# Query heads in pairs on half the array, latent scores from rounded parts, and a selection threshold searched two bits a step

## What was changed

- Index and sparse attention: the keys aren't padded with zeros any more. Two heads of 64 features lie on partitions 0 to 63 and 64 to 127, and their matmuls alternate; the value products of the two alternate too, into the two halves of the output partitions. The 16 halo rows of sparse attention are taken out of the row of items and go first.
- Latent scores: query and key are split into a rounded part and a rest of type fp32r, and an item takes four fp32r products instead of two of fp32. The rotary parts are put together by a matmul with a table of zeros and ones.
- Keys and queries: the latent query's projection, norm and the index weights go first; keys are transposed and stored two tiles at a time; the memsets of the zero halves go.
- Selection: the first step tests the sign, 15 steps test three candidates each (two by Sign on ScalarE, one by a count on VectorE), and the last step tests one bit. The halo's 64 copies test different candidates, and a matmul with a table of zeros and ones adds the flags of one token; five such rounds of 6 bits stand between a sign test and a last bit. The halo's threshold is finished between the steps 12 to 16.

```diff
     k.c_kv = add("kv", kb=56)
+    k.c_cqw = add("cqw", after=k.c_out[1])
     k.c_aq = add("aq", after=k.c_out[1])
-    k.c_iq = add("iq", after=k.c_out[1])
-    k.c_cqw = add("cqw")
+    k.c_iq = add("iq")
...
+    k.q_rope, k.qa_hi, k.qa_lo = (p("latent_rope_q_parts", [96, 8, OWN], 77.75, F32R), p("latent_q_on_rank_hi", [P, 8, OWN], 184, F32R),
+                                  p("latent_q_on_rank_lo", [P, 8, OWN], 216.25, F32R))
...
-    jobs = [(k.c_aq, b, aqT) for b in range(4)] + [(k.c_iq, b, iqT) for b in range(4)] + [(k.c_cqw, b, cqT) for b in range(2)]
+    jobs = [(k.c_cqw, b, cqT) for b in range(2)] + [(k.c_aq, b, aqT) for b in range(4)] + [(k.c_iq, b, iqT) for b in range(4)]
...
+                for i in (2 * n, 2 * n + 1):
+                    tr(banks[:, ik, (i % 2) * P:(i % 2 + 1) * P], ik2[:, i, :])
+                    ins = tr(banks[:, ik, (2 + i % 2) * P:(3 + i % 2) * P], kv[:, i, C_CKV:C_CKV + P])
+                ins.then_inc(turned, 1)
+                for i in (2 * n, 2 * n + 1):
+                    ins = tr(banks[0:96, kr, (i % 2) * P:(i % 2 + 1) * P], kr3[:, i, :])
+                ins.then_inc(turned, 1)
+                for i in (2 * n, 2 * n + 1):
+                    for g in range(2):
+                        ins = tr(banks[:, ak, ((i % 2) * 2 + g) * P:((i % 2) * 2 + g + 1) * P], ak4[:, i, g * P:(g + 1) * P])
...
+            for g in range(4):
+                if g == 0:
+                    pe.wait_ge(late, 3)
+                if g == 2:
+                    pe.wait_ge(by_act, 9)
+                    pe.wait_ge(by_dve, 9)
+                for e in range(2):
+                    rows = slice(64 * e, 64 * e + 64)
+                    ins = nc.tensor.matmul(banks[:, ON_RANK_BANKS[2 * (g // 2) + e], (g % 2) * OWN:(g % 2 + 1) * OWN],
+                                           wukT[rows, g, :], qn[rows, g, :], start=True, stop=True)
+                    if g % 2:
+                        ins.then_inc(qa_mm, 1)
+            pe.wait_ge(by_act, 12)
+            pe.wait_ge(by_dve, 12)
+            for r in range(2):
...
+            def keys(n):
+                tok = slice(2 * n * P, (2 * n + 2) * P)
+                _, ik, kr = KEY_BANKS[n % 2]
+                dve.wait_ge(by_act, 3 * n + 1)
+                V.tensor_copy(k.ikT[:, tok], banks[:, ik, 0:2 * P]).then_inc(by_dve, 1)
+                V.tensor_tensor(k.ckv_lo[:, tok], banks[:, ik, 2 * P:4 * P], k.ckv_hi[:, tok], ALU.subtract).then_inc(by_dve, 1)
+                dve.wait_ge(by_act, 3 * n + 2)
+                V.tensor_tensor(k.k_rope[32:64, tok], banks[32:64, kr, 0:2 * P], k.k_rope[32:64, tok], ALU.subtract).then_inc(by_dve, 1)
+
...
+            def head_pair(g):
+
+                if g == 1:
+                    pe.wait_ge(halo_sum, 2)
+                elif g > 1:
+                    pe.wait_ge(relu, 2 * g - 2)
+                for cols in halves:
+                    for h in (2 * g, 2 * g + 1):
+                        rows = slice(64 * (h % 2), 64 * (h % 2) + 64)
+                        ins = nc.tensor.matmul(pair(h)[:, cols], k.iqT[rows, g, HALO:OWN], k.ikT[rows, cols], start=True, stop=True)
+                        if cols.start:
+                            ins.then_inc(mm, 1)
+
...
+OWN_SHIFTS = tuple(range(29, 0, -2))
+HALO_SHIFTS = (25, 19, 13, 7, 1)
...
-            return [(k.qa[:, n, own_t], k.ckvT), (k.qf[:, n, own_t], k.kr_pad)]
-        return [(k.qaz[:, :], k.ckvT), (k.qrz[:, :], k.kr_pad)]
+            hi, lo, rope = k.qa_hi[:, n, own_t], k.qa_lo[:, n, own_t], k.q_rope[:, n, own_t]
+        else:
+            hi, lo, rope = k.qaz_hi[:, :], k.qaz_lo[:, :], k.qrz[:, :]
+        return [(hi, k.ckv_hi), (hi, k.ckv_lo), (lo, k.ckv_hi), (rope, k.k_rope)]
...
-    N, BITS = att.N, 32
-
-    logits_at = [0, 1] + [4 + (13 * n) // 4 for n in range(N - 2)]
-    shares_at = [bit + 1 for bit in logits_at]
-    stored_at = [bit + 2 for bit in logits_at]
+    N, STEPS = att.N, 2 + len(OWN_SHIFTS)
+    LAST = STEPS - 1
+
+    logits_at = [0] + [2 * n - 1 for n in range(1, N)]
+    shares_at = [step + 1 for step in logits_at]
+    stored_at = [step + 2 for step in logits_at]
+    halo_sign_at = {0: 0, 1: 1, 3: 2, 5: 3, 7: 4, 9: 5, 11: 6}
...
+            def own_signs(step):
+                act.wait_ge(tried, step)
+                for c in (0, 2):
+                    act.wait_ge(signs, sign_number["own", step, c] - 1)
+                    nc.scalar.activation(junk_act[:, :], k.isc[:, 0, :], ACT.Sign, scale=-1.0, bias=cand.bitcast(F32)[:, c:c + 1],
+                                         accum_out=below[:, c:c + 1]).then_inc(signs, 1)
+
+            def halo_sign(n):
+                act.wait_ge(halo_tried, n + 1)
+                if n:
+                    act.wait_ge(signs, sign_number["halo", n] - 1)
+                nc.scalar.activation(junk_act[:, :], k.isc[:, 1, :], ACT.Sign, scale=-1.0, bias=halo_cand.bitcast(F32),
+                                     accum_out=halo_below).then_inc(signs, 1)
...
+            def count(n, threshold):
+                if n >= 2:
+                    dve.wait_ge(counted, n - 1)
+                V.tensor_scalar(junk[:, n % 2, :], k.isc[:, 0, :], threshold, 0.0, ALU.is_lt, ALU.add, accum_out=below[:, 1:2]).then_inc(counted, 1)
...
+            def halo_update(n):
+                dve.wait_ge(halo_summed, n)
+                V.tensor_scalar(halo_bits, halo_sum, float(1 << HALO_SHIFTS[n - 1]), None, ALU.mult).then_inc(halo_read, 1)
+                dve.wait_ge(halo_read, n)
+                halo_done(V.tensor_tensor(best[:, 1:2], best[:, 1:2], halo_bits, ALU.bitwise_xor))
+                if n < 5:
...
+            for n in range(STEPS):
                 if n == 0:
+                    count(n, 0.0)
+                elif n < LAST:
+                    dve.wait_ge(tried, n)
+                    count(n, cand.bitcast(F32)[:, 1:2])
+                    if n > 1:
+                        d.mark(V.tensor_tensor(best[:, 0:1], best[:, 0:1], digit_bits, ALU.bitwise_xor))
                 else:
+                    dve.wait_ge(tried, n)
+                    count(n, cand.bitcast(F32)[:, 0:1])
+                if n in (3, 5, 7, 9, 11):
+                    halo_update((n - 1) // 2)
                 if n in logits_at:
                     att.logits_dve(dve, logits_at.index(n))
+                if n == 0:
+                    halo_first()
                 if n in shares_at:
+                    item = shares_at.index(n)
+                    if 1 <= item <= 5:
+                        halo_flags(item)
+                    att.shares_dve(dve, item)
+                if n >= 12:
+                    halo_end(n)
+                dve.wait_ge(counted, n + 1)
                 if n == 0:
+                    step_done(V.tensor_scalar(took, below[:, 1:2], float(T - TOPK), None, ALU.is_le))
+                    step_done(V.tensor_scalar(best[:, 0:1], took, 1.0, None, ALU.subtract))
+                    V.tensor_tensor(cand, best[:, 0:1].to_broadcast([P, 3]), own_table[:, 0, :], ALU.bitwise_xor).then_inc(tried, 1)
+                elif n < LAST:
+                    if n == 1:
+                        dve.wait_ge(constants, 3)
+                    dve.wait_ge(signs, sign_number["own", n, 2])
+                    step_done(V.scalar_tensor_tensor(out=flags, in0=below, scalar=1.0, in1=limits, op0=ALU.mult, op1=ALU.is_le, accum_out=digit))
+                    step_done(V.tensor_scalar(digit_bits, digit, float(1 << OWN_SHIFTS[n - 1]), None, ALU.mult))
+                    if n < LAST - 1:
+                        V.scalar_tensor_tensor(out=cand, in0=own_table[:, n, :], scalar=digit_bits, in1=best[:, 0:1].to_broadcast([P, 3]),
+                                               op0=ALU.bitwise_xor, op1=ALU.bitwise_xor).then_inc(tried, 1)
+                    else:
+                        step_done(V.tensor_tensor(best[:, 0:1], best[:, 0:1], digit_bits, ALU.bitwise_xor))
+                        V.tensor_scalar(cand[:, 0:1], best[:, 0:1], 1, None, ALU.bitwise_xor).then_inc(tried, 1)
                 else:
+                    step_done(V.tensor_scalar(took, below[:, 1:2], float(T - TOPK), None, ALU.is_le))
+                    step_done(V.copy_predicated(best[:, 0:1], took.bitcast(U32), cand[:, 0:1]))
+            raised(0)
+            ranked(0)
...
+            def scores_of(g):
+
+                if g:
+                    pe.wait_ge(logit, 2 * g)
+                for cols in halves:
+                    for h in (2 * g, 2 * g + 1):
+                        ins = nc.tensor.matmul(scores(h)[:, cols], k.aqT[rows(h), g, own_t], k.akT[rows(h), g // 2, cols], start=True, stop=True)
+                        if cols.start:
+                            ins.then_inc(scored, 1)
+
...
+            def values(g):
+
+                pe.wait_ge(stored, 4 * g + 4)
+                for j in range(NT):
+                    for h in (2 * g, 2 * g + 1):
```

(172 more changed lines are left out.)

537 lines of the change are left out of this document (296 added, 241 removed).

## The program it belongs to

```python
# branch a: an index picks 256 keys per query, then attention over them
dots = einsum('bqhd,bsd->bqhs', qi, ki)                  # 8 index heads of 64
iscore = einsum('bqh,bqhs->bqs', wi, relu(dots))
iscore = where(pos[:, None, :] <= posb[:, :, None], iscore, -inf)
_, idx = top_k(iscore, 256)
sc = einsum('bqgrd,bqkgd->bqgrk', qg, k[idx]) * 64 ** -0.5
o_a = einsum('bqgrk,bqkgd->bqgrd', softmax(sc), v[idx])
# branch b: latent attention, rank 128 and 32 rotary features
sc = (einsum('bqhd,bshd->bhqs', qn, k_nope) + einsum('bqhd,bsd->bhqs', qr, k_rope)) * 96 ** -0.5
o_b = einsum('bhqs,bshd->bqhd', softmax(causal(sc)), v_b)
# then
merged = sigmoid(g_a) * (o_a @ w_a) + sigmoid(g_b) * (o_b @ w_b)
h = h + merged @ w_out;  h = h + conv_ffn(rmsnorm(h))
```

## Baseline

| what | value |
|---|---|
| time, median of 3 runs | 1203.58 us (1190.49 to 1205.39) |
| the profiled execution | 1214.44 us, span 1212.7 us on core 5, the slowest |
| spans of the 8 cores | 1179.9 to 1212.7 us |
| busy of the span | PE 89%, PEld 72%, DVE 47%, ACT 36%, POOL 8% |
| keys and queries | from about 752 to 817 us |
| index scores | to 847.7 us |
| selection and latent attention | to 965.8 us; the bit search ends at 947.2 us |
| sparse attention | its result is stored from 1030.84 us |
| VectorE's last copies in it | begin at 1030.84 us, 12.09 us idle before them on PE |
| chain that ended last | the feed-forward's last product, 88 matmuls of 38.66 us from 1166.42 us |

### Its profile

How to read it: one execution, slowest core, us unless ns; L and a number is a source line. 1 busy time by engine, 2 the same in 40 slices (tenths; PEclk the granted TensorE clock), 3 DMA queues, 4 the chain that set the end, 5 groups by cost and what they waited for, 6 DMA issues and landing times. The chain is left out here.

```text
span 1212.7 us, 16643 instructions; the slowest of 8 cores (1179.9 to 1212.7 us)
## 1 busy us (share of the span) xinstructions
PE 1079.8 (89%) x6584; PEld 878.5 (72%) x6584; DVE 567.3 (47%) x1136; ACT 432.7 (36%) x912; POOL 91.6 (8%) x164
## 2 busy tenths in 40 slices
PE   3689999997999998999799999779998599689997
PEld 2558789986899887965578888653576467689963
DVE  0613347453133836257737754464678842223311
ACT  2522443463422446246512322133566243023310
POOL 2000030000003000020032121100000000001100
PEclk8899989997998998999999999767788698789999
DMA  8800100011100003153031105600011110478861
GB/s 273 286 1 16 55 1 1 1 71 69 49 22 1 1 1 111 64 157 134 8 100 36 37 2 170 200 15 0 1 70 70 70 71 1 134 285 289 300 249 65
DMA packets 13844, 105.74 MB, mean 87 GB/s; under 512 B 4219, under 2 KB 4843, under 8 KB 8007
## 3 DMA queue, kind: packets, MB, share of 16 engines
q1 hardware_dynamic: 10022, 103.05, 25.1%
q10 hardware_dynamic: 3680, 1.61, 0.6%
q0 software_dynamic: 64, 0.02, 0.0%
HBM read 102.97 MB, written 0.64 MB: 85 GB/s over the span
## 5 line engine op out<-in xcount | busy, mean ns | idle before, releaser
L320 PE MATMUL banks<-chunk_hi,h_hi_at 128*128 128x256 f32 (+1 forms) x384 | 118.7, 309 | 3.6 <-DVE chunk_lo L427 2.6
L321 PE MATMUL banks<-chunk_lo,h_hi_at 128*128 128x256 f32 (+1 forms) x384 | 117.0, 305 | 0.0
L322 PE MATMUL banks<-chunk_hi,h_lo 128*128 128x256 f32 (+1 forms) x384 | 116.9, 304 | 0.0
L320 PE MATMUL banks<-h_hi_at,chunk_hi 128*128 128x512 f32 x224 | 91.4, 408 | 10.5 <-DVE chunk_lo L427 8.4
L322 PE MATMUL banks<-h_hi_at,chunk_lo 128*128 128x512 f32 x224 | 89.2, 398 | 0.0
L321 PE MATMUL banks<-h_lo,chunk_hi 128*128 128x512 f32 x224 | 89.2, 398 | 0.0
L2720 PE MATMUL banks<-ffn_inT,weights_at 128*128 128x130 f32 x704 | 81.6, 280 | 4.8 <-PEq L2590 4.8
L2720 PEld LDWEIGHTS banks<-ffn_inT,weights_at 128*128 128x128 f32 x704 | 81.5, 195 | 5.0 <-issue 5.0
L320 PEld LDWEIGHTS banks<-chunk_hi,h_hi_at 128*128 128x128 f32 x384 | 75.1, 196 | 8.4 <-DVE chunk_lo L427 3.0
L321 PEld LDWEIGHTS banks<-chunk_lo,h_hi_at 128*128 128x128 f32 x384 | 75.1, 195 | 2.5
L322 PEld LDWEIGHTS banks<-chunk_hi,h_lo 128*128 128x128 f32 x384 | 75.0, 195 | 2.5
(11 more groups left out here) (464 smaller groups left out, 2162.2 us busy)
## 6 DMA issues: line engine op xcount, KB each, us to landing
weights_at<-in_chunk_up SPq DMA_DIRECT2D x11, 2048.0 KB, 9.1
ada_weights<-in_chunk_ada SPq DMA_DIRECT2D x4, 2048.0 KB, 26.0
weights_at<-in_chunk_out SPq DMA_DIRECT2D x4, 2048.0 KB, 13.1
weights_at<-in_chunk_gate SPq DMA_DIRECT2D x4, 2048.0 KB, 8.1
weights_at<-in_chunk_down SPq DMA_DIRECT2D x4, 2048.0 KB, 8.4
x_tiles<-in_x SPq DMA_DIRECT2D x4, 1024.0 KB, 26.4
ada_gate_weights<-in_chunk_ada SPq DMA_DIRECT2D x2, 2048.0 KB, 15.8
x_ring<-in_x SPq DMA_DIRECT2D x8, 512.0 KB, 4.2
```

What stands on the lines that cost most here:

```text
L320: nc.tensor.matmul(out, a_hi, b_hi, start=start, stop=False)
L321: nc.tensor.matmul(out, a_hi, b_lo, start=False, stop=False)
L322: return nc.tensor.matmul(out, a_lo, b_hi, start=False, stop=stop)
```

## Expected

The prediction took the touched stages, about 280 us, to be in series with the rest, so their savings leave the total: selection 14, sparse attention 15, index 8, keys and queries 9, together 46 us, giving 1158 us (1136 to 1180).

## On the chip

Faster: a run takes 3.7% less time than it did.

The changed kernel took 0.963 of the time of the kernel before (95% interval 0.955 to 0.971), so about 44 us less. Its undisturbed runs took 1156.69 and 1158.17 us; in the other two, 1212.44 and 1248.24 us, one die had a lower clock, so their median of 1185.31 us isn't the number to compare. The profiled execution took 1156.69 us; its span is 1154.7 us on core 2, and the spans of the cores are 1141.6 to 1154.7 us, where they were 1179.9 to 1212.7.

A forecast was written before the change was run, and what follows sets the result against it.

The forecast's parts named there:

- Selection, 14 us forecast: Selection stage: shorter search and one selection tail instead of two, some 104 us against 118, 14 us saved.
- ScalarE paces the new steps: Selection search: ScalarE sets the pace, about 6.6 us for one step, 3.8 for the other, eight pairs, 83 us.
- Sparse attention, 15 us forecast: Sparse attention: two heads at once save 15 us, halo's shorter products 3, new waits take back 3; 15 saved.
- Index scores, 8 us forecast: Index stage: bound by TensorE, 27 of 30 us, until VectorE's 1.3 us a head limits it; 8 us saved.
- Keys and queries, 9 us forecast: Keys and queries: lose VectorE's many small copies and the late norm, gain the splitting; 9 us saved.
- The late norm: Keys and queries: its removal counted, with fewer small copies and the added splitting, in the 9 us saved.
- The way to no gain: Array halves don't overlap, costing 20 us; ScalarE's signs stretch selection, costing 14: 1192 us; chance within 2% 0.11.

## Afterwards

### Why the prediction was right, and which steps missed

The forecast was 1158 us; the two runs to compare took 1156.69 and 1158.17. The kernel became faster because five stretches of serial stages lost 43.7 us together (mean of the cores), and nothing gave it back. The largest single term is that two heads of 64 features work at once on the two halves of TensorE's array: in sparse attention the products of the eight heads kept TensorE busy for 16.8 us instead of 32.6 (core 0). With both heads' scores on the same half and no alternation of the values, sparse attention took 67.9 us instead of 54.0, though some 4 us of this are a lower clock. The total came out closer than its terms, and that is luck: sparse attention and the index lost 6.4 us less than forecast, keys and queries 3.9 more.

- **Selection, 14 us forecast, 14.2 measured (111.1 to 96.9 in the mean of the cores): the size was right, the reason half wrong, and the agreement is in part luck.** The 14 were worked out on core 5, as 118 less 104; there the stage went from 117.3 to 97.2 us, 20.1 less. The forecast held that VectorE, TensorE and ScalarE took turns and that the fp32r scores wouldn't be cashed in. But TensorE paced the items: it worked without a gap at 9.52 us an item on core 2 (granted clock 0.79) and at 7.89 on core 0 (1.00), and the stage took 114.8 and 106.9 us on them. With the search of before put back and the split scores kept, the part with the items took 85.5 us, as in the changed kernel (85.9) and 7.8 less than before (93.3). So the split scores gave that part. The two-bit search gave the end, 17.8 to 11.0 us, because the halo's threshold and ranking moved in between the steps. In the part with the items it gave nothing once the scores were split. With the scores formed twice under the new search, which brings back about the fp32 scores' cost, the part took 90.7 us: of 93.3 the search alone would have brought 2.6.
- **ScalarE paces the new steps: right.** The forecast of 6.6 and 3.8 us for a pair of steps stands against 9.53 us measured for both together, 0.9 shorter. The stage also depends little on the clock now: 95.7 to 97.9 us on cores whose clock was 0.75 to 0.92 in its search, where it was 106.8 to 117.3.
- **Sparse attention, 15 us forecast, 11.4 measured (65.4 to 54.0).** The forecast was 15 us for two heads at once, 3 for the halo's shorter products, and 3 taken back by new waits. TensorE's busy time fell by 18.2 us, which is the first two together; by groups on core 0 it was 15.8 for the heads' products and 7.1 for the halo's, against transposes that took 1.9 longer. The term that missed is the waits: TensorE's idle time in the stage grew by 6.8 us, from 3.2 to 10.0, not by 3. Between the pairs it waits for ScalarE's stores, 3.29 and 1.39 us in one stretch, and the block of scores behind such a wait took 3.36 us instead of 2.07.
- **Index scores, 8 us forecast, 5.2 measured** from the first product on (7.2 on core 5, from whose rows it was worked out). The part up to the halo's sum went from 10.1 to 7.8 us, as the halo's products are 4 records and no longer 8; the part behind it went from 16.9 to 13.9. VectorE's eight sums of 1.28 us do become the limit at the end, but in between the first and second pair TensorE waits for the halo's sum (1.3 us on core 4), and on core 2 the mean clock was only 0.63.
- **Keys and queries, 9 us forecast, 12.9 measured.** The late norm was named, but not what hung on it: with the norm and the latent products moved back behind the other queries' rotations, the stage took 53.6 us instead of 46.1. TensorE stood 6.20 us, and then its 24 records took 5.5 us instead of 3.4. The remaining 5.4 us are argued only: VectorE stores the keys in 12 operations instead of 32 (5.1 us instead of 9.2 on core 0), and turns the rotary queries once instead of four times.
- **The way to no gain** needed halves that don't overlap and a selection stretched to its old length. The halves do overlap: 8 score records took 1.99 us on two halves, 3.70 on one. The Trainium skill says in "TensorE: Matmul & The Clock Gate", section "Part 3: Packing small matmuls", that matmuls on different tiles of the array run at once. The traces agree by these two numbers. The selection took 96.9 us, not 111.1. The 20 us that the loss of overlap was priced at were too few for the two stages: without it they took 67.9 and 35.0 us, 27.2 more than in the changed kernel, because the clock fell with it.

### What to carry to other kernels

Before sizing a faster product by the engine that is busiest in a stage, look at one period of the loop: if the timeline of TensorE shows no idle time there, its work is the period, even if VectorE is busy for most of the stage (94 of 122 us here). Heads of 64 features belong on the two halves of the array rather than in tiles padded with zeros. When TensorE gets faster by that, count the waits that it then runs into: here they took back 6.8 of 18.2 us. A faster search helps only where it is on the path; what a shorter search surely buys is room to put the work behind it in between its steps.

### What the runs showed of the hardware

- Scores on two row halves kept their overlap when four records of one head came before four of the other (1.99 us for 8), while value products into two column halves lost most of it (1.97 to 3.33 us) with 16 before 16. The runs don't tell whether the length of the block or the kind of half makes the difference.
- With all index products on one half, the clock was 0.51 on core 2, which is the level of 1.2 GHz, for 35.6 us, though TensorE was busy for 34.28 of them; it had been idle 2.48 us just before. On core 0 the first 8 records ran in 3.70 us, the higher level, and after 1.32 us without work the next 24 took 20.84. From the halo's sum on all eight cores took 24.8 to 24.9 us. With the two halves in use the index stage had 0.63 to 0.91 on the cores of the changed kernel. In sparse attention three such blocks ran at 3.70 to 3.91 us on core 2 and the fourth, behind a wait of 2.43 us and slow transposes, at 7.19. What decided between the levels isn't shown.
- The kernel before took 106.8 to 106.9 us for its selection on the four cores whose clock was 0.90 during the search, and 113.7 to 117.3 on the four with 0.78 to 0.81, in one execution. The changed kernel narrowed the spread of the cores' spans from 32.8 to 13.1 us.
